# Half-chunk loads and half-product slot release in the expert weight stream of a two-block layer

**Trace summary.** The page is one execution under the profiler, slowest core; times in us unless marked ns, Lnnn a source line. Parts: engine busy times, 40 slices in busy tenths (PEclk is TensorE's granted clock), DMA queues, the critical chain, the costliest instruction groups (busy, mean ns, idle before and its releaser), DMA issues.

```text
span 2189.7 us, 26580 instructions
## 1 busy us (share of the span) xinstructions
PE 1826.3 (83%) x11550; PEld 1221.3 (56%) x11550; DVE 859.4 (39%) x1797; ACT 215.2 (10%) x414; POOL 17.7 (1%) x42
## 2 busy tenths in 40 slices
PE   9996675566665665566699999999999999999998
PEld 7762332222222221222299758699579947869973
DVE  2332110111011111110176752476767666347675
ACT  2420000000000000000110011100010002201000
POOL 1100000000000000000000000000000000000000
PEclk9998887788778887788899999999999999999999
DMA  9269999999999999999965444464546454325540
GB/s 273 83 279 411 427 429 425 429 427 428 427 426 428 427 428 428 428 427 427 385 219 190 177 159 146 134 203 164 186 141 203 163 190 140 131 77 174 190 181 33
DMA packets 188977, 604.66 MB, mean 276 GB/s; under 512 B 18033, under 2 KB 139307, under 8 KB 163771
## 3 DMA queue, kind: packets, MB, share of 16 engines
q1 hardware_dynamic: 183232, 595.51, 70.4%
q10 hardware_dynamic: 5627, 7.42, 1.0%
HBM read 601.86 MB, written 1.05 MB: 275 GB/s over the span
## 4 chain that ended last, share of the span: by engine, by line
PE 67%; DMA 28%; SPq 3%; DVE 1%; issue 1%; ACT 0%; DVEq 0%
PE banks L1374 25%; DMA e_W<-in_expert_w_gate 12%; PE banks L1403 12%; DMA e_W<-in_expert_w_up 8%; DMA e_W<-in_expert_w_down 8%; PE banks L940 8%; PE banks L1455 4%; PE banks L202 3%; PE banks L950 3%; PE banks L1502 2%; PE banks L1605 2%; PE banks L1464 1%; SPq L918 1%; SPq L916 1%; PE banks L926 1%; PE banks L400 1%
## 5 line engine op out<-in xcount | busy, mean ns | idle before, releaser
L940 PE MATMUL banks<-e_W,e_xT 128*32 128x512 f32 x2048 | 288.9, 724 | 176.0 <-DMA e_W<-in_expert_w_gate 88.6
L940 PEld LDWEIGHTS banks<-e_W,e_xT 128*32 128x32 f32 x2048 | 80.0, 130 | 372.9 <-issue 372.0
L950 PE MATMUL banks<-e_W,e_hT 128*32 128x512 f32 x960 | 136.2, 731 | 134.9 <-DMA e_W<-in_expert_w_down 134.9
L1374 PE MATMUL banks<-x_xs,x_sums 128*128 128x128 f32 x2112 | 243.0, 275 | 0.0
L1374 PEld LDWEIGHTS banks<-x_xs,x_sums 128*128 128x128 f32 x2112 | 239.4, 192 | 0.0
L1374 PE MATMUL banks<-x_xT,x_ring 128*128 128x128 f32 x1408 | 164.7, 275 | 1.6 <-DVE x_xT L1820 0.8
L1374 PEld LDWEIGHTS banks<-x_xT,x_ring 128*128 128x128 f32 x1408 | 160.9, 192 | 3.8 <-issue 1.8
L950 PEld LDWEIGHTS banks<-e_W,e_hT 128*32 128x32 f32 x960 | 37.8, 132 | 222.6 <-issue 222.6
L1150 DVE TENSOR_TENSOR c_h<-c_h,banks 128x1024 f32<-128x1024 f32 x30 | 36.6, 1221 | 305.2 <-PE banks L978 305.2
L1403 PE MATMUL banks<-x_sums,x_hs 128*128 128x512 f32 x264 | 125.0, 592 | 0.0
L1146 DVE TENSOR_TENSOR e_xT<-banks,e_fng 128x512 f32<-128x512 f32 x32 | 20.6, 685 | 251.6 <-PE banks L926 251.6
(11 more groups left out here) (477 smaller groups left out, 2071.1 us busy)
## 6 DMA issues: line engine op xcount, KB each, us to landing
e_W<-in_expert_w_up SPq DMA_DIRECT2D x64, 2048.0 KB, 21.2
e_W<-in_expert_w_gate SPq DMA_DIRECT2D x60, 2048.0 KB, 21.0
e_W<-in_expert_w_down SPq DMA_DIRECT2D x56, 2048.0 KB, 22.1
x_ring<-in_ffn_w_gate SPq DMA_DIRECT2D x44, 1024.0 KB, 5.4
x_ring<-in_ffn_w_up SPq DMA_DIRECT2D x44, 1024.0 KB, 7.5
x_ring<-in_ffn_w_down SPq DMA_DIRECT2D x44, 1024.0 KB, 5.0
e_W<-in_expert_w_down SPq DMA_DIRECT2D x16, 1024.0 KB, 14.1
x_ring<-in_w_in_mlstm SPq DMA_DIRECT2D x13, 1024.0 KB, 5.2
```

The lines of the kernel that those rows point to most:

```text
L940: i = pe.matmul(ps[SLOT * j:SLOT * (j + 1), b, :], E.xT[:, x, k, SLOT * j:SLOT * (j + 1)], E.W[:, slot0 + j, k * DE:(k + 1) * DE], start=( ...
L950: i = pe.matmul(ps[SLOT * j:SLOT * (j + 1), 2 + c, :], E.hT[:, f, SLOT * j:SLOT * (j + 1)], E.W[:, slot0 + j, f * D + c * 512:f * D + (c + ...
L1374: mm = pe.matmul(ps[:, bank, lo + which * P:lo + (which + 1) * P], a, b, start=(k == 0), stop=(k == 3))
```

**Old kernel.**

| what | before |
|---|---|
| time, median of 3 executions | 2190.26 us (2189.78 to 2190.89) |
| profiled execution, its own time | 2191.54 us |
| its span in the trace | 2189.7 us |
| TensorE busy | 1826.3 us (83%) |
| VectorE busy | 859.4 us (39%) |
| main DMA queue | 183232 packets, 595.51 MB |
| expert chunks loaded as one 2048 KB transfer behind the start (L918) | 172 |
| chunks loaded as two halves (L909) | 8, as 16 transfers of 1024 KB |

**Task.**

```python
D_MODEL, N_EXPERTS, TOP_K, D_EXPERT = 1024, 64, 2, 512
# expert_w_gate, expert_w_up: (1, 64, 1024, 512); expert_w_down: (1, 64, 512, 1024)

def hier_moe(u, wg, bg, we, be, w_gate, w_up, w_down):
    ...
    def expert_block(args):
        xb, e = args
        hdn = jax.nn.silu(xb @ w_gate[e]) * (xb @ w_up[e])
        return hdn @ w_down[e]

    ys = lax.map(expert_block, (xs, block_expert)).reshape(n_slots, D)
    out = jnp.zeros((n_tok + 1, D), f32).at[slot_tok].add(ys.astype(f32) * slot_gate[:, None])[:n_tok]
    return out.reshape(B, L, D).astype(u.dtype)
```

**Modification.** Every chunk from 8 up to the last four is now loaded as two halves of columns: 1 MiB each, 8 KB in each partition. The first half waits for `early`, which is now raised in the middle of every gate, up and down product, the second for `spent`, as the whole load did. Both halves raise the same arrival count, and TensorE still waits for both halves of all four chunks before it starts a product. The order on the queue is chunk by chunk, so the second half of a chunk stands before the first half of the next one. The last four chunks are loaded as before; only the counts that they wait on are renumbered.

```diff
@@ sync @@
             dst = E.W[:, c % SLOTS, :]
-            if c < 2 * SLOTS:
+            if c < XCHUNKS - QUAD:
                 for x in range(2):
                     if x == 0:
                         sp.wait_ge(self.early, QUAD * (c // QUAD - 1))
                     else:
                         sp.wait_ge(self.spent, c - SLOTS + 1)
                     sp.dma_start(dst[:, x * 2 * D:(x + 1) * 2 * D], expert_chunk(K, c)[:, x * 2 * D:(x + 1) * 2 * D])\
                       .then_inc(E.arrived[c % SLOTS], 16)
                 continue
             sp.wait_ge(self.spent, c - SLOTS + 1)
-            if c >= XCHUNKS - QUAD:
-                dst = dst.rearrange("p (e k n) -> p e k n", e=QUAD, k=2)
-                for k in range(2):
-                    sp.dma_start(dst[:, :, k, :], expert_chunk(K, c)[:, :, k, :]).then_inc(self.half[c % QUAD] if k else E.arrived[c % SLOTS], 16)
-                continue
-            sp.dma_start(dst, expert_chunk(K, c)).then_inc(E.arrived[c % SLOTS], 16)
+            dst = dst.rearrange("p (e k n) -> p e k n", e=QUAD, k=2)
+            for k in range(2):
+                sp.dma_start(dst[:, :, k, :], expert_chunk(K, c)[:, :, k, :]).then_inc(self.half[c % QUAD] if k else E.arrived[c % SLOTS], 16)
@@ tensor @@
-        def out_of(slot0):
+        def out_of(slot0, first=False):
             for f in range(4):
                 for c in range(2):
                     for j in range(QUAD):
                         i = pe.matmul(...)
+                if first and f == 1:
+                    i.then_inc(self.early, QUAD)
             return i
@@ out_of_slice @@
-                    pe.wait_ge(E.arrived[c % SLOTS], 16 * (c // SLOTS + 2))
+                    pe.wait_ge(E.arrived[c % SLOTS], 16 * (2 * (c // SLOTS)))
@@ wait_chunk @@
-            pe.wait_ge(E.arrived[c % SLOTS], 16 * (c // SLOTS + 1 + (c >= SLOTS)))
+            pe.wait_ge(E.arrived[c % SLOTS], 16 * (2 * (c // SLOTS) + 1))
@@ loop over quads @@
-            into(0, at % SLOTS, q % 2, 2 * q + 1, first=(q == 0)).then_inc(self.spent, QUAD)
+            into(0, at % SLOTS, q % 2, 2 * q + 1, first=True).then_inc(self.spent, QUAD)
...
-            into(1, (at + QUAD) % SLOTS, q % 2, first=(q == 0)).then_inc(self.spent, QUAD)
+            into(1, (at + QUAD) % SLOTS, q % 2, first=True).then_inc(self.spent, QUAD)
...
-                out_of((at + 2 * QUAD) % SLOTS).then_inc(self.spent, QUAD)
+                out_of((at + 2 * QUAD) % SLOTS, first=True).then_inc(self.spent, QUAD)
```

**Effect.** The kernel now needs 0.61% more time.

| | before | after |
|---|---|---|
| median of 4 executions each | 2190.02 us (2189.67 to 2190.89) | 2203.60 us (2202.63 to 2204.04) |
| ratio, 95% interval | | 1.0061 (1.0049 to 1.0073) |
| span of the profiled execution | 2189.7 us | 2201.4 us |
| packets on the main DMA queue | 183232 | 208000 |

The account below looks back on a forecast made before the run. The prediction took the expert stream to be bound by the DMA engines. To 2190.3 us it added 0 for the early release and 6 for smaller pieces, giving 2196 us, range 2189 to 2205.

Parts of the forecast that it names:

- the stream is bound by the DMA engines: Expert stream: DMA share 1.01 at 428 GB/s, so no idle time in the stream to fill.
- the early release brings nothing: Expert stream: first halves go some 4.6 us sooner into a queue 10 us deep, worth 0 us.
- smaller pieces cost 6 us: Expert stream: 172 loads go from 16 KB to 8 KB in a partition; 7.9 us more worked out, 6 us taken.
- a fixed cost for each piece would make it 15 us: Upper end, from ring loads with 1 KB pieces: about 11 ns for each of 22016 more pieces on 16 engines, 15 us.
- slower: Whole kernel: the outcome that it ends slower than before, chance 0.54.
- same: Whole kernel: the outcome that its time stays the same as before, chance 0.40.
- SyncE has the time for twice the issues: SyncE, issuing the expert loads: twice the issues cost only time that it has; no us added to the sum.

**Why the prediction was right on direction and cause, and short on size.**

**The main cause.** Each load of 16 KB in a partition became two pieces of 8 KB, and by these runs every piece costs a DMA engine about 10 ns beside its bytes. 172 chunks with a piece more in each of 128 partitions are 22016 more pieces, 1376 on each of 16 engines; 13.6 us over 1376 is 9.9 ns. The stream's rate says the same: at 428 GB/s one engine takes 16384 B / 26.75 GB/s = 612.5 ns for a piece, at 421 GB/s two pieces of 8192 B take 622.7 ns, 10.2 ns more. With 8 KB pieces in the kernel before, and nothing else of the change, it took 2203.49 us against 2190.78; with 4 KB pieces it took 2228.63 us, which is 37.9 us over 4128 more pieces on each engine, 9.2 ns each. The traces' records of single packets show it directly: from 400 to 500 us a piece of 16 KB took 616 ns on average, one of 8 KB 314 ns and one of 4 KB 164 ns, so two halves take 12 ns more than the whole and four quarters 40 ns more. The records overlap a little (the DMA share is 1.01, with 4 KB pieces 1.03), so they come out slightly above the cost in time.

**That the stream is bound by the DMA engines, so that the early release brings nothing: right.** The prediction read a DMA share of 1.01 and a gate load that took 29.64 us to land where its group needs 19.6 us, so that a load sent some us earlier only waits longer in the queue. It expected the first half about 4.6 us sooner; after the change it went out 3.2 us earlier, and the product behind it began 1.2 us later. With the early release taken back and the halves kept, the time was 2203.74 us against 2203.60 us.

**That smaller pieces cost 6 us: the right term, less than half its size; it measured 13.6 us.** The prediction took the rate of 8 KB pieces from the only 35 us in which the old kernel had them, 424 GB/s against 428, worked out 7.9 us and rounded down to 6. The steady rate is 421 GB/s: 360.7 MB take 856.8 us at 421 and 842.8 us at 428, 14.0 us more. A difference of 4 GB/s was too small to be read from 35 us: the new kernel shows 422 in that same stretch and 421 behind it, with 8 KB pieces throughout. From 180 to 205 us, where both kernels move 8 KB pieces, both show 423 GB/s. From 205 to 215 us the old kernel's trace already has 51 pieces of 16 KB among 468, at 425 GB/s, so its window was not of one size. Why 8 KB pieces ran 2 GB/s faster in that early stretch than later is not shown.

**That a fixed cost for each piece would make it 15 us: this upper end was the nearer one.** It came from another stage, the loads of the second block's weights behind the stream, at 334 GB/s, nearly all in 1 KB pieces (5712 of them, beside 400 of 2 KB): 1024 B / 20.9 GB/s is 49 ns where 1024 B at the stream's rate are 38 ns, hence 11 ns a piece. With a difference of 11 in 49, against 4 in 428, that row carried the number better than the short window, and the sum should have rested on it. The range reached to 2205 us through this estimate alone, and the measured time lies only 1.4 us below its end. Of the chances, 0.54 stood on slower: the loss is clear of the noise (ratio 1.0049 to 1.0073), but at 0.6% it is so small that "same", which had 0.40, describes it nearly as well.

**That SyncE has the time for twice the issues: right.** 344 transfers of 1 MiB with 8 KB pieces took 2203.60 us, 172 transfers of 2 MiB with 8 KB pieces 2203.49 us. The 16 small packets that come with each transfer, 2752 more in all, don't show in the time beyond the scatter of the executions, about 3 us. The Trainium skill, page "DMA: Bandwidth & Descriptors", section "Anatomy of one DMA — SWDGE (gpsimd) path", calls the write to the semaphore essentially free; these two times agree within that scatter. The about 2 us fixed for each transfer that the same section gives don't appear in these two times; further loads were already in the queue.

Whether the 10 ns arise at the read from HBM or at the write into SBUF stays open: in every run the pieces were cut on both sides.

**What to carry to other kernels.**

Where the DMA engines already run at their full rate (here a share of 1.01 at 428 GB/s) with loads waiting in the queue, look for nothing from an earlier release of a buffer: it brought nothing here. With all 128 partitions in each load, the number of pieces moved the time: count the contiguous runs of all partitions before and after, divide by 16, and charge about 10 ns each as an estimate from these runs. Shorter runs in a partition cost rate even at these sizes (428 GB/s with 16 KB, 421 with 8 KB, 409 with 4 KB), while the size of one transfer (1 or 2 MiB, with 8 KB pieces) did not matter. Take the cost of a piece from the stage with the smallest pieces, where it is a large part of each, and not from a short window of large ones.

**What the runs showed of the hardware that was not expected.**

Loads of 64 partitions at a time, with 16 KB pieces, ran at 222 to 224 GB/s early in the stream, against 428 GB/s with 128 partitions, and the kernel took 2637 to 2796 us in place of 2191 us, although a load of the other 64 partitions always followed on the queue. The Trainium skill, page "SBUF — State Buffer", section "Door 1: The DMA port swizzle (why `[64,N]` ≈ `[32,N]`)", states that partitions 0 to 63 reach 8 of the 16 DMA ports, about 218 GB/s, and the section "\"Can I just issue two DMAs to hit both halves?\"" on that page states that a second transfer for the other half hardly helps. The early rate of 222 to 224 GB/s is near that but slightly above it, so 218 GB/s is no strict limit here. Later in that run the rate went up and down (296 GB/s from 800 to 900 us, 231 from 900 to 1000 us), which no run here explains.
